# Folding the four key products in two steps: VectorE adds the two halves, TensorE transposes the sum

### What does this kernel compute?

```python
def cross_attention(h, m, w_q, w_kv, w_o):
    b, s, _ = h.shape                      # D_MODEL 2048, 4 heads of 512, 256 memory tokens
    q = jnp.einsum('bsd,de->bse', h, w_q).reshape(b, s, N_CROSS_HEADS, CROSS_HEAD_DIM)
    k, v = jnp.split(jnp.einsum('bmd,de->bme', m, w_kv), 2, axis=-1)
    ...
    scores = jnp.einsum('bshd,bmhd->bhsm', q.astype(jnp.float32), k.astype(jnp.float32)) * CROSS_HEAD_DIM ** -0.5
    p = jax.nn.softmax(scores, axis=-1)
    o = jnp.einsum('bhsm,bmhd->bshd', p, v.astype(jnp.float32)).astype(h.dtype).reshape(b, s, D_MODEL)
    return jnp.einsum('bse,ed->bsd', o, w_o)
```

### What does the change do?

The copy of a key product takes only its lower half (partitions 64 to 127) into `z`. VectorE adds the upper half from PSUM to it in four instructions of 64 x 512, and TensorE transposes the sum, 16 tiles of 64 x 128. The fold of a key product moves from behind slab 0 of the next one to behind slab 1, and its scores from behind slab 2 to behind slab 3. The other products are folded as before; the folds of the UP products stay behind slab 1.

```diff
 for h in range(2):                                   # TensorE, fold(e)
     for k in range(h * HK, (h + 1) * HK):
+        if KEY <= e < VALUE:
+            if k % 4 == 0:
+                pe.wait_ge(on["summed"], 4 * (e - KEY) + k // 4 + 1)
+            last = nc.tensor.transpose(folded_half(e, h)[:, k % HK],
+                                       z[0:T, k // 4, k % 4 * P:(k % 4 + 1) * P], ident[0:T, 0:T])
+            continue
         if k % 4 == 0:
             pe.wait_ge(on["copied"], 4 * e + k // 4 + 1)
         last = mm(folded_half(e, h)[:, k % HK], z[:, k // 4, k % 4 * P:(k % 4 + 1) * P], fold_rows[:],
...
 if e - 1 in LATE_FOLD:                               # TensorE, behind wide_product(e, i)
-    if i == (0 if e < VALUE else 1):
+    if i == 1:
         fold(e - 1)
-    if i == 2 and KEY <= e - 1 < VALUE:
+    if i == 3 and KEY <= e - 1 < VALUE:
         cross_scores(e - 1)
...
 for b in range(4):                                   # ScalarE, copy_products(e)
-    fn(z[:, b], wide(e, b)[:], ACT.Copy).then_inc(on["copied"], 1)
+    if KEY <= e < VALUE:
+        fn(z[0:T, b], wide(e, b)[T:2 * T], ACT.Copy).then_inc(on["copied"], 1)
+    else:
+        fn(z[:, b], wide(e, b)[:], ACT.Copy).then_inc(on["copied"], 1)
...
+def sum_products(e):                                 # VectorE
+    for b in range(4):
+        dve.wait_ge(on["copied"], 4 * e + b + 1)
+        tt(z[0:T, b], wide(e, b)[0:T], z[0:T, b], ALU.add).then_inc(on["summed"], 1)
...
     weigh(NH - 2)                                    # VectorE, attend_memory()
     wide_lo(FIRST[VALUE] + 1)
+    sum_products(last)
     key_lo(last)
     wide_lo(FIRST[VALUE] + 2)
     score_in(last)
...
     if KEY + 1 < e < VALUE and i == 1:               # VectorE, its order over the slabs
         score_in(e - 2)
     if e == VALUE and i == 1:
         attend_memory()
+    if KEY < e < VALUE and i == 2:
+        sum_products(e - 1)
     if KEY < e < VALUE and i == 3:
         key_lo(e - 1)
     if g > IN_TAIL and not (e == VALUE and 1 <= i <= HI + 1):
         wide_lo(g)
```

More of the change, by code:

```diff
@@ L124 @@
 dn_gbev dn_dd dn_dt dn_cols dn_colexp dn_eg gla_dist gla_decay sb_l sb_z x_gained st_hi x_added mem_rstd mem_hi
-tail_folded score_low score_max score_exp pm_hi u_hi dve_chain gla_sums q_scales u_relu key_hi
+tail_folded score_low score_max score_exp pm_hi u_hi dve_chain gla_sums q_scales u_relu key_hi summed
 """.split()
```

### Where does the old version spend its time?

The page is one execution under the profiler, slowest core; times in us unless marked ns, Lnnn a source line. Parts: engine busy times, 40 slices in busy tenths (PEclk is TensorE's granted clock), DMA queues, the critical chain, the costliest instruction groups (busy, mean ns, idle before and its releaser), DMA issues.

```text
span 1259.7 us, 15673 instructions; the slowest of 8 cores (1235.2 to 1259.7 us)
## 1 busy us (share of the span) xinstructions
PE 1110.5 (88%) x6574; PEld 875.7 (70%) x6574; DVE 810.4 (64%) x853; ACT 637.1 (51%) x657; POOL 41.0 (3%) x118
## 2 busy tenths in 40 slices
PE   5899999999999999998198899988988887876776
PEld 3788888888888888886176698765766664544445
DVE  4686456364533354334279775888889887877777
ACT  5532222223213332334378775777777766666665
POOL 7000000000002000000000000000000000000000
PEclk9799999999999999999588898999989989899999
DMA  8454233133332234237597993899999999999995
GB/s 254 168 171 152 80 134 135 69 134 107 114 116 101 104 131 166 83 119 224 193 333 240 337 372 120 266 350 347 331 346 341 337 336 345 337 341 337 345 348 213
DMA packets 45256, 285.83 MB, mean 227 GB/s; under 512 B 8945, under 2 KB 8961, under 8 KB 11138
## 3 DMA queue, kind: packets, MB, share of 16 engines
q1 hardware_dynamic: 42496, 282.17, 64.6%
q10 hardware_dynamic: 2690, 2.67, 0.7%
HBM read 284.29 MB, written 0.52 MB: 226 GB/s over the span
## 4 chain that ended last, share of the span: by engine, by line
PE 56%; DMA 19%; DVE 18%; ACT 5%; issue 1%; SPq 0%; DVEq 0%; ACTq 0%
DVE ring L1991 15%; DMA ring_raw<-in_w_mlp_down_dram 13%; PE slab_ps L608 9%; PE slab_ps L610 8%; PE slab_ps L609 8%; PE slab_ps L640 6%; PE mix_ps L1005 3%; ACT ring_hi L1389 3%; DMA mem_n<-in_mem_dram 2%; DMA ring_raw<-in_w_mlp_up_dram 2%; PE slab_ps L1015 2%; PE mix_ps L1002 2%; PE mix_ps L1015 2%; PE slab_ps L1005 2%; DMA x_all<-in_x_dram 1%
## 5 line engine op out<-in xcount | busy, mean ns | idle before, releaser
L1991 DVE TENSOR_TENSOR ring<-ring_raw,ring_hi 128x2048 fp32r<-128x2048 f32 x207 | 466.0, 2288 | 79.1 <-ACT ring_hi L1389 78.7
L1389 ACT ACTIVATE ring_hi<-ring_raw 128x2048 fp32r<-128x2048 f32 (+1 forms) x209 | 394.7, 1906 | 101.4 <-DMA ring_raw<-in_w_mlp_down_dram 59.1
L608 PE MATMUL slab_ps<-act,w_hi 128*128 128x512 f32 (+1 forms) x496 | 212.6, 429 | 13.0 <-DVE act L1605 13.0
L610 PE MATMUL slab_ps<-act,w_lo 128*128 128x512 f32 (+1 forms) x496 | 196.3, 396 | 0.0
L609 PE MATMUL slab_ps<-act,w_hi 128*128 128x512 f32 (+1 forms) x496 | 195.8, 395 | 0.0
L1005 PE MATMUL mix_ps<-ring,st 128*128 128x512 f32 x400 | 125.0, 425 | 11.6 <-DVE ring L1991 9.1
L1002 PE MATMUL mix_ps<-ring_hi,st 128*128 128x512 f32 x400 | 121.0, 415 | 10.1 <-ACT ring_hi L1389 5.1
L608 PEld LDWEIGHTS slab_ps<-act,w_hi 128*128 128x128 f32 (+1 forms) x496 | 93.6, 189 | 35.8 <-issue 18.3
L610 PEld LDWEIGHTS slab_ps<-act,w_lo 128*128 128x128 f32 (+1 forms) x496 | 93.2, 188 | 22.5 <-issue 0.6
L1005 PEld LDWEIGHTS mix_ps<-ring,st 128*128 128x128 f32 x400 | 75.7, 199 | 47.0 <-DVE ring L1991 32.3
L609 PEld LDWEIGHTS slab_ps<-act,w_hi 128*128 128x128 f32 (+1 forms) x496 | 93.9, 189 | 16.0 <-issue 1.6
(11 more groups left out here) (397 smaller groups left out, 1302.9 us busy)
## 6 DMA issues: line engine op xcount, KB each, us to landing
ring_raw<-in_w_mlp_up_dram SPq DMA_DIRECT2D x64, 1024.0 KB, 23.6
ring_raw<-in_w_mlp_down_dram SPq DMA_DIRECT2D x64, 1024.0 KB, 33.0
w_raw<-in_w_first_dram SPq DMA_DIRECT2D x30, 1024.0 KB, 5.5
own_raw<-in_w_first_dram SPq DMA_DIRECT2D x26, 1024.0 KB, 5.5
ring_raw<-in_w_mix_out_dram SPq DMA_DIRECT2D x16, 1024.0 KB, 12.9
ring_raw<-in_w_cross_q_dram SPq DMA_DIRECT2D x16, 1024.0 KB, 8.1
ring_raw<-in_w_key_t_dram SPq DMA_DIRECT2D x16, 1024.0 KB, 13.1
ring_raw<-in_w_value_dram SPq DMA_DIRECT2D x16, 1024.0 KB, 8.2
```

The lines of the kernel that those rows point to most:

```text
L608: mm(ps, wh, xh, start=first, stop=False)
L610: return mm(ps, wl, xh, start=False, stop=last)
L1389: fn(ring_hi[g % HI][:, lo:up], ring_raw[g % RING][:, lo:up], ACT.Copy).then_inc(on["wide_hi"], 1)
L1991: tt(ring[g % RING][:], ring_raw[g % RING][:], f32(ring_hi[g % HI][:]), ALU.subtract).then_inc(on["wide_lo"], 1)
```

### How fast was the old version?

| | before |
|---|---|
| time, median of 3 runs | 1261.84 us (1261.7 to 1266.51) |
| profiled execution: its time, and the span of its slowest core | 1261.63 us, 1259.7 us |
| spans of the eight cores | 1235.2 to 1259.7 us |
| PE busy | 1110.5 us (88%) |
| VectorE (DVE) busy | 810.4 us (64%) |
| ScalarE (ACT) busy | 637.1 us (51%) |
| q1, the queue that carries the weights | 282.17 MB, 64.6% of 16 engines |
| chain that ended last | PE 56%, DMA 19%, DVE 18%, ACT 5% |
| in that chain, 755.99 us: four matmuls with a low part of a slab | 0.93 us |
| all 32 matmul records of one key fold, DMA share while the keys run (735 to 750 us) | 3.68 us, 1.01 |

### What was expected?

The prediction took TensorE to bound the key products, with VectorE's order now hurting. Its terms, 5 + 1.5 + 1 = 7.5 us and perhaps 0.5 for a lower clock, led to 1270 us, range 1264 to 1275.

### Faster or slower?

Slower: a run takes 0.69% more time than it did.

| | before | after |
|---|---|---|
| time, median | 1264.47 us (5 runs) | 1271.83 us (1270.75 to 1276.05, 5 runs) |
| ratio | | 1.0069, 95% interval 1.0052 to 1.0086 |
| span of the slowest core | 1259.7 us (core 1) | 1269.9 us (core 0) |
| PE, DVE, ACT busy | 1110.5, 810.4, 637.1 us | 1109.4, 819.1, 637.1 us |
| from the first key matmul to the first VALUE matmul, mean of the 8 cores | 78.3 us (75.7 to 80.0) | 86.35 us (86.0 to 86.8) |

The kernel is 0.69% slower. The last two rows are read from the timelines of all cores: the change loses 8.0 us between the first key product and the first VALUE product, and from there on all cores take about 472 us, before as after.

The account below looks back on a forecast made before the run.

Parts of the forecast that it names:

- the order: VectorE's list in the key products: scores behind slab 3 come before the next slab 1's low part, which starts 1.47 us later.
- 2.6 us of additions a head: VectorE, key products: four additions a head of about 0.65 us each, 2.6 us.
- in one row: VectorE, 1.47 us after scores: low part 2.28, additions 2.6, low part 2.28, key split 1.29, low part 2.28; 12.2 us.
- a sum of 7.5 us: Whole kernel: 5 us for third and fourth head, 1.5 for the second, 1 behind the last head.
- 0.5 for the clock: Whole kernel: perhaps 0.5 us more for a lower granted clock where TensorE waits.
- 5 us were forecast: Third and fourth head: 17.1 to 17.5 us each from scores to scores, 2.5 us more than before.
- the sum had 13.1: End of scores to next scores: VectorE's row of 12.2 us and the low half of slab 3, 0.9 us.
- the way to the first scores: Second head, which waits for no scores: put 1.5 us later.
- Behind the third scores: Behind the last head: scores, exponential, low part and additions line up before the fold, about 1 us more.
- 2 us a fold: TensorE, four folds: 32 records in 3.68 us become 16 transposes at about 0.1 us, 2 us less each.
- The strongest way to the other side: Key products: VectorE keeps its low parts ahead, shorter folds count, 4 x 2 us less, 1254 us; chance of faster 0.08.
- The delay passes on: Until the first VALUE slabs: ring full, DMA nearly idle (0.14); from 802 us at 1.00, nothing later wins time back.

### Why was the prediction right, and where its terms were off?

**The main cause.** The kernel is slower because the scores of a key product were moved from behind slab 2 to behind slab 3. With that one place put back in the changed kernel, and the additions and the transposes left in, the kernel took 1.0002 of the time before (0.9990 to 1.0014) instead of 1.0069. With that one place moved in the kernel before, and nothing else, it took 1.0053. Behind slab 3 nothing covers what must follow the scores: ScalarE moves their lower half out and VectorE adds the halves, for which TensorE's next slab waits 0.92 us, as it writes the same bank; VectorE takes the maximum, and only behind it in VectorE's list stands the low part of the slab after that. Behind slab 2 the 1.85 us of slab 3 cover it. The Trainium skill, "TensorE: Matmul & The Clock Gate", section "Architectural detail: the array is 16× 32×32, not 1× 128×128", says that ScalarE's and VectorE's queues are strictly first in, first out. The trace agrees for VectorE: in the changed kernel it stood idle for 3.33 us ahead of the score halves, with that low part behind them in its list. With the low part put ahead of them it ran in that time, and the stretch from scores to scores fell from 16.8 to 15.8 us.

**The additions.** The prediction named them and the order together: 2.6 us of additions a head (they take 2.39 us in the chain of waits of the changed kernel), in one row with low parts and the split of the key. As a description of the kernel after that is right; that chain, from the end of one head's scores to the next scores, reads as it was forecast. But the additions are not the cause by themselves. With the folds by matmul and no additions, at the places that the change has, a head takes 17.15 us, longer than with them (16.8). With the additions and the scores behind slab 2 it takes 14.2 us, shorter than before (14.8). With fold and scores both at their old places the additions cost 0.20% (0.10 to 0.30), and there a head takes 14.65 us where the granted clock stays at 1.00. They are a link in a chain that the place of the scores closes.

**The terms.** The forecast of 1270 us was the 1261.84 us of the first three runs, a sum of 7.5 us and 0.5 for the clock. The medians of five runs lie 7.4 us apart, and the stretch from the first key matmul to the first VALUE matmul grew by 8.0 us on the mean of the cores (78.3 to 86.35). The terms were less exact than the sum, and that they add up so well is in part luck. For the two stretches from one head's scores to the next 5 us were forecast, 4.2 measured: from the end of the scores to the next scores it is 12.83 us, where the sum had 13.1 and an upper figure of 13.5. For the way to the first scores 1.5 us were forecast, without a working, and 2.7 measured; moving the scores behind slab 3 in the kernel before, and nothing else, adds 1.8 us there, about the 1.85 us of slab 3. Behind the third scores the prediction put 1 us, for scores, exponential, low part and additions that stand in line before the last fold. The mean grew by 1.1 us, but not as that term has it. On the five cores whose clock fell there before the change too, the stretch to the first VALUE matmul is 29.8 us before and 29.9 after; on the other three it grew from 26.9 to 29.6, and there the clock falls only with the change. The size of this term is luck: on the five cores the longer line and the shorter fold about cancel, and the rest came with the clock of the three.

**The short folds.** The prediction let 16 transposes save 2 us a fold; they save 2.4: 1.21 to 1.31 us where nothing holds them up, against 3.68 for the matmuls. The Trainium skill, "Perfetto Trace Analysis", section "Transposes", advises to use the transpose for a transpose and not a plain matmul. On TensorE alone this case agrees, with these 1.21 to 1.31 us against 3.68, though the matmuls also did the addition that VectorE now does. It gains little all the same: with the scores back behind slab 2 and the fold behind slab 1, the best places that were tried, VectorE is busy 13.83 of 14.23 us a head, so 0.6 us a head is all that comes through, and the whole kernel takes 1.0002 of the time. The strongest way to the other side in the prediction was that VectorE keeps its low parts ahead, worth 4 x 2 us. No run met that condition. Even in the kernel with the scores put back TensorE is busy only 13.24 of 14.23 us and waits for VectorE, which has itself become the bound.

**The delay passes on.** Forecast, and shown: from the first VALUE matmul to the end it is 470.6 to 474.9 us on the eight cores before and 471.3 to 472.9 after. Until the first VALUE slab is used DMA idles (a share of 0.01), and then it runs at 0.99; a delay ahead of that point is paid in full.

**The clock.** The prediction put half a microsecond aside for a lower granted clock where TensorE waits. The trace shows such a fall, and it weighs more than that. Behind the last key product TensorE now has 0.44 us of work in 3 us (771 to 774 us) and 0.58 in the next 3, and the granted clock goes from 1.00 to 0.64 and 0.50:

```profile
771.00:774.00 3.00, 0.44 (x4) 0.24 (x2) 1.24 (x5) 1.35 (x4) 0.00 (x0) 1.00 0.26 109
774.00:777.00 3.00, 0.58 (x6) 0.45 (x6) 3.00 (x3) 2.14 (x5) 0.00 (x0) 0.64 0.00 0
777.00:780.00 3.00, 2.85 (x17) 2.44 (x18) 2.57 (x5) 0.93 (x2) 0.00 (x0) 0.50 0.00 0
```

The last transposes take 2.48 us there instead of 1.3, and the last scores 5.49 instead of 4.0. Before, five of the eight cores fell to that level too and three did not. Here are two cores of the kernel before, which made the third scores at the same time to 0.3 us, one of the five and one of the three (granted clock 0.50 and 1.00):

```profile
769.00:772.00 3.00, 3.00 (x14) 3.00 (x14) 0.47 (x1) 0.49 (x1) 0.00 (x0) 0.50 0.00 0
```

```profile
769.00:772.00 3.00, 2.94 (x22) 2.65 (x22) 0.86 (x3) 2.40 (x2) 0.00 (x0) 1.00 0.03 5
```

From the first key matmul to the first VALUE matmul the five took 79.8 to 80.0 us and the three 75.7; of the difference 2.9 us lie behind the third scores. After, all eight fall there and take 86.0 to 86.8 us. So the stretch grew by 6.3 us on the five cores and by 10.9 on the three, and by this count, an estimate, some 1.7 us of the 8.0 us of the mean are the clock's, where 0.5 was forecast.

### What carries over to other kernels?

Before moving a producer to a later place in an engine's list, ask what its consumers do next and what covered them until now: the reading of a result, the release of its bank and the other engine's next item all stand behind it. Work that is taken off the bounding engine is worth no more than the room that the next engine has left (here 0.6 us of 2.4 a head), and with strict lists a kernel can lose to waits while neither engine is full. When a change moves both an operation and its place, try each alone; here one line, put back, took the whole loss away.

### What did the runs show of the hardware that was not expected?

Half the partitions save no time. An addition of 64 x 512 on VectorE takes 0.67 us, the subtraction of 128 x 512 takes 0.67 to 0.69; four copies of 64 x 512 on ScalarE take 2.04 us, four of 128 x 512 take 2.06 to 2.07. So the change moved work to VectorE and took next to none off ScalarE (11.33 us a head before, 11.31 after).

The granted clock can fall in the middle of a stretch in which TensorE is busy three quarters of the time, and not on every core: with the additions at the old places one head took 15.8 us on four cores and 14.6 to 14.8 us on the other four. In the kernel before it fell behind the last key product on five cores and stayed at 1.00 on three, with the same program on all of them. What decides between them stays open.
